# One decoder layer: stages that are not separated by clearing semaphores, an earlier gather, and a weighted sum on TensorE

### Which function is being tuned?

```python
mix = hybrid_mixer(h, ...)                       # in-projection, conv, scan, attention, out-projection
h = layer_norm(ALPHA * h + mix, ln1_g, ln1_b)
ffn = grouped_moe(h, router_w, router_b, w_gate, w_up, w_down)
ple = jax.nn.sigmoid(h @ ple_gate_w) * (p @ ple_w)
h = layer_norm(ALPHA * h + ffn + ple, ln2_g, ln2_b)

# grouped_moe: every token goes to 2 of 32 experts (both of one group of 4)
y_e = (silu(x_e @ w_gate[e]) * (x_e @ w_up[e])) @ w_down[e]
ffn[t] = gate[t, 0] * y[t, 0] + gate[t, 1] * y[t, 1]
```

### What was edited?

1. The clearing of all semaphores and the second barrier behind stages one and three are gone. The next stage waits for the stores that it reads; GpSimd clears the spent semaphores within `run_mix`.
2. `run_mix` stores the rows before gain and bias are applied; ScalarE's copies of the finished rows into `h` wait until the tile's store has landed. `x_gain` holds gain and bias, and the experts' stage applies them as it takes the turned rows out of PSUM: one half by two operations of VectorE, the other by eight of ScalarE (before: one copy of ScalarE for each half).
3. The first gather, the clearing of `xg` and the first load of the embedding's weights are issued in `run_mix`.
4. In the experts' stage TensorE turns the next expert's rows ahead of turning the hidden rows, not behind the embedding's products.
5. In `run_result` tiles 1 to 3 are summed by products with diagonal matrices that hold the gates; VectorE adds the sum to `h`. Tile 0 stays with VectorE. Gain and bias, spread over the partitions by TensorE, are copied to SBUF by ScalarE.
6. `p_in` and `parts` lie elsewhere, and the load of `p_in` is issued later.

```diff
@@ run_projection, ends of the engines' programs
-                act.wait_ge(conv_stored, 16 * (1 + CONV_PANELS))
...
-                for t in range(TT):
-                    pool.wait_ge(stored[t], 16 * (LAST + 1 - CONV_PANELS))
@@ run_mix, SyncE
+                sp.wait_ge(keep.xbc_stored, keep.xbc_stores)
                 sp.dma_start(xbc[:, XT:CT, :], src[:, 0:bc, :]).then_inc(xbc_here[0], 16)
...
+                for t in range(TT):
+                    sp.wait_ge(keep.z_stored[t], keep.z_stores)
                 sp.dma_start(z[:], scr.zT.rearrange("(i p) n -> p i n", p=P)).then_inc(z_here, 16)
...
+                    sp.dma_start(keep.x_gain[:, n], v[0].rearrange("(h p k) -> p h k", h=2, k=KG)).then_inc(p_here, 16)
...
                 for j in range(GU_CHUNKS):
                     gate_and_up(j)
                 for t in range(TT):
-                    sp.wait_ge(back_out, (t + 1) * (DK // 4))
-                    sp.dma_start(scr.h1[t * P:(t + 1) * P, :], h[:, t, :]).then_inc(h_stored, 16)
-                sp.wait_ge(h_stored, 16 * TT)
+                    sp.wait_ge(normed, t + 1)
+                    sp.dma_start(scr.h1[t * P:(t + 1) * P, :], h[:, t, :]).then_inc(h_stored[t], 16)
+                pg = keep.gain[:].rearrange("p a n -> p (a n)").rearrange("p (k n) -> p k n", n=UW)
+                sp.dma_start(pg, ple_gate_w[0].rearrange("(k p) n -> p k n", p=P)[:, :, 0:UW]).then_inc(keep.emb_here, 16)
+                sp.dma_start(keep.pw[:], ple_w[0].rearrange("(k p) n -> p k n", p=P)[:, :, 0:UW]).then_inc(keep.emb_here, 16)
@@ run_mix, ScalarE
                     act.wait_ge(turned_back, u + 1)
+                    if u % (DK // 4) == 0:
+                        act.wait_ge(h_stored[t], 16)
                     act.activation(h[:, t, cols], turn[u % 4][:], ACT.Copy).then_inc(back_out, 1)
@@ run_mix, GpSimd
+                for s in keep.spent:
+                    pool.sem_clear(s)
...
+                pool.memset(keep.xg[:], 0.0).then_inc(filled, 1)
...
+                for t in range(TT):
+                    pool.wait_ge(h_stored[t], 16)
+                pool.wait_ge(tokens_ready, 1)
+                pool.indirect_dma_start(out=keep.xg[:], out_offset=None, in_=scr.h1.rearrange("t (h c) -> (t h) c", h=2),
+                                        in_offset=bass.IndirectOffsetOnAxis(ap=keep.slot_token[:, 0:1], axis=0),
+                                        bounds_check=2 * SEQ - 1, oob_is_err=False).then_inc(keep.x_here, 16)
@@ run_moe
-        def x_from_psum(act, half, done):
-            own = xT[:].rearrange("p (h j k) n -> p j h k n", h=2, j=2)[:, half]
-            act.activation(own, turn[half][:, :].rearrange("p (k h n) -> p h k n", h=2, n=CAP), ACT.Copy).then_inc(done, 1)
+        def x_parts(half):
+            own = xT[:].rearrange("p (h j k) n -> p j h k n", h=2, j=2)[:, half]
+            gains = [keep.x_gain[:, n].rearrange("p h (j k) -> p j h k", j=2)[:, half] for n in range(2)]
+            return own, turn[half][:, :].rearrange("p (k h n) -> p h k n", h=2, n=CAP), gains
+
+        def x_by_vector(dve, done, count):
+            own, source, gains = x_parts(0)
+            every = (P, 2, KG // 2, CAP)
+            dve.tensor_tensor(own, source, gains[0].unsqueeze(3).broadcast_to(every), ALU.mult).then_inc(x_scaled, 1)
+            dve.wait_ge(x_scaled, count)
+            dve.tensor_tensor(own, own, gains[1].unsqueeze(3).broadcast_to(every), ALU.add).then_inc(done, 1)
+
+        def x_by_scalar(act, done):
+            own, source, gains = x_parts(1)
+            for h in range(2):
+                for kk in range(KG // 2):
+                    last = act.activation(own[:, h, kk], source[:, h, kk], ACT.Identity, bias=gains[1][:, h, kk:kk + 1],
+                                          scale=gains[0][:, h, kk:kk + 1])
+            last.then_inc(done, 1)
@@ run_moe, TensorE, one expert
                             hidden(pe, j).then_inc(gu_used, 1)
+                        pe.wait_ge(x_here, 16 * (e + 2))
+                        turn_x(pe, x_turned, free=e + 1)
                         pe.wait_ge(hid_out, 1 + e + 1)
                         pe.wait_ge(act_ready, e + 1)
                         turn_hidden(pe).then_inc(hid_turned, 1)
                         embedding(n, i)
-                        pe.wait_ge(x_here, 16 * (e + 2))
-                        turn_x(pe, x_turned, free=2 * e + 1)
@@ run_moe, ends of the engines' programs
-                for i in range(2):
-                    act.wait_ge(y_stored[i], STORED * (N_EXP // 2))
@@ run_result, TensorE
-                    last = pe.matmul(wide[:, j // 4, cols], k.ones[0:1, :], rows[0:1, j // 4, cols], start=True, stop=True)
-                last.then_inc(gain_ready, 1)
+                    pe.matmul(wide[:, j // 4, cols], k.ones[0:1, :], rows[0:1, j // 4, cols], start=True, stop=True).then_inc(spread_out, 1)
+                pe.wait_ge(weigh_ready, 2 * (TT - 1))
+                for t in range(1, TT):
+                    pe.wait_ge(copied, 4 if t % 2 else 8)
+                    if t >= 3:
+                        pe.wait_ge(summed, t - 1)
+                    for n in range(2):
+                        pe.wait_ge(y_here[n][t], 16)
+                    for j in range(4):
+                        cols = slice(j * PW, (j + 1) * PW)
+                        for n in range(2):
+                            last = pe.matmul(wide[:, (t + 1) % 2, cols], weigh[:, t - 1, n, :], y[n][:, t, cols], start=(n == 0), stop=(n == 1))
+                    last.then_inc(weighed, 1)
@@ run_result, ScalarE
+                for j in range(8):
+                    cols = slice((j % 4) * PW, (j % 4 + 1) * PW)
+                    act.wait_ge(spread_out, j + 1)
+                    act.activation(rows[:, j // 4, cols], wide[:, j // 4, cols], ACT.Copy).then_inc(copied, 1)
@@ run_result, VectorE
+                for t in range(1, TT):
+                    for n in range(2):
+                        dve.tensor_scalar(weigh[:, t - 1, n, :], k.ident[:], keep.gate[:, n, t:t + 1], None, ALU.mult).then_inc(weigh_ready, 1)
+
                 def add(t):
+                    if t:
+                        dve.wait_ge(weighed, t)
+                        dve.tensor_tensor(res[:, t, :], wide[:, (t + 1) % 2, :], res[:, t, :], ALU.add).then_inc(summed, 1)
+                        return
@@ decoder_layer
-        def clear_semaphores():
-            nc.clear_and_free_semaphores(taken)
-            nc.all_engine_barrier()
-            taken.clear()
```

More of the change, by code:

```diff
@@ L179, in run_projection @@
         skip_here, skip_spread = sem("skip_here"), sem("skip_spread")
-        taps_ready, conv_step, silu_done, conv_stored, passed_act = \
-            (sem(n) for n in ("taps_ready", "conv_step", "silu_done", "conv_stored", "passed_act"))
+        taps_ready, conv_step, silu_done, conv_stored = \
+            (sem(n) for n in ("taps_ready", "conv_step", "silu_done", "conv_stored"))
         dve_step = sem("dve_step")
@@ L212, in conv_count @@
             return 2 * CONV_TAPS * (t // 2 + 1) - 1 + t % 2
+        keep.z_stored, keep.z_stores = stored, 16 * (LAST + 1 - CONV_PANELS)
+        keep.xbc_stored, keep.xbc_stores = conv_stored, 16 * (1 + CONV_PANELS)
+        keep.pool_loads = [iq_here, heads_here]
         with nc.Block() as block:
@@ L874, in run_mix @@
             sem("mv_ready"), sem("var_ready"), sem("root_ready"), sem("rstd_ready"), sem("shift_ready")
-        normed, h_stored = sem("onormed"), sem("h_stored")
+        normed, h_stored = sem("onormed"), [sem(f"h_stored{t}") for t in range(TT)]
         rw = sb("router_sb", [P, DK, N_EXP])
@@ L962, in _ @@
                     sp.dma_start(turned_rows[n * DK:(n + 1) * DK, :], v[0].rearrange("(k c) -> k c", c=P)).then_inc(p_here, 16)
-                sp.dma_start(p_in[:], p[0, 0].rearrange("(t p) n -> p t n", p=P)).then_inc(p_here, 16)
+                    sp.dma_start(keep.x_gain[:, n], v[0].rearrange("(h p k) -> p h k", h=2, k=KG)).then_inc(p_here, 16)
                 sp.dma_start(rw[:], router_w.rearrange("(k p) n -> p k n", p=P)).then_inc(rw_here, 16)
                 sp.dma_start(rb_row[:], router_b.rearrange("(a n) -> a n", a=1)).then_inc(rw_here, 16)
-                for n in range(HALF + CH, OUT_CHUNKS):
+                for n in range(HALF + CH, HALF + CH + 2):
+                    chunk(n)
+                sp.wait_ge(x_added, TT)
+                sp.dma_start(p_in[:], p[0, 0].rearrange("(t p) n -> p t n", p=P)).then_inc(p_here, 16)
+                for n in range(HALF + CH + 2, OUT_CHUNKS):
                     chunk(n)
@@ L1453, in _ @@
                 link(dve.tensor_copy(ends[:], misc_bank[0:1, N_EXP:2 * N_EXP]))
-                tt(below[:], ends[:].unsqueeze(1).broadcast_to((1, MAX_OVER, N_EXP)),
+                tt(below, ends[:].unsqueeze(1).broadcast_to((1, MAX_OVER, N_EXP)),
                    numbers[:].unsqueeze(2).broadcast_to((1, MAX_OVER, N_EXP)), ALU.is_le)
```

(78 more changed lines are left out.)

70 lines of the change are left out of this document (36 added, 34 removed).

### What does the profiler show before the change?

The page is one execution under the profiler, slowest core; times in us unless marked ns, Lnnn a source line. Parts: engine busy times, 40 slices in busy tenths (PEclk is TensorE's granted clock), DMA queues, the critical chain, the costliest instruction groups (busy, mean ns, idle before and its releaser), DMA issues. The chain is left out here.

```text
span 2065.3 us, 23448 instructions
## 1 busy us (share of the span) xinstructions
PE 1907.4 (92%) x9103; PEld 1221.3 (59%) x9103; DVE 581.4 (28%) x1073; ACT 470.8 (23%) x770; POOL 109.0 (5%) x149
## 2 busy tenths in 40 slices
PE   7999999999999799996999998999989999999982
PEld 6777777877788677774545444454444544444440
DVE  3223335864565274754000000000000000000007
ACT  3223332223333454233111010110101101011013
POOL 0000000000000000000000000000000000000000
PEclk9999999999999999997999999999999999999995
DMA  6333333432333442536899999999999999999955
GB/s 240 102 113 112 112 112 105 149 106 88 132 132 122 176 141 72 179 116 265 366 418 417 428 417 428 427 419 427 418 427 428 417 427 418 426 428 416 427 213 244
DMA packets 113327, 568.55 MB, mean 275 GB/s; under 512 B 17876, under 2 KB 36992, under 8 KB 85632
## 3 DMA queue, kind: packets, MB, share of 16 engines
q1 hardware_dynamic: 95602, 524.91, 63.3%
q0 software_dynamic: 14864, 35.68, 4.7%
q10 hardware_dynamic: 2816, 7.37, 1.0%
HBM read 546.38 MB, written 38.83 MB: 283 GB/s over the span
## 5 line engine op out<-in xcount | busy, mean ns | idle before, releaser
L1539 PE MATMUL mbank<-gu,xT 128*64 128x512 f32 x2048 | 455.7, 602 | 32.3 <-DMA gu<-in_w_up 31.6
L1539 PEld LDWEIGHTS mbank<-gu,xT 128*64 128x64 f32 x2048 | 150.7, 139 | 332.6 <-issue 306.5
L312 PE MATMUL bank<-xhi,whi 128*128 128x512 f32 x704 | 283.6, 403 | 6.4 <-issue 5.3
L312 PE MATMUL bank<-xlo,whi 128*128 128x512 f32 x704 | 276.1, 392 | 0.0
L312 PE MATMUL bank<-xhi,wlo 128*128 128x512 f32 x704 | 275.7, 392 | 0.0
L1554 PE MATMUL mbank<-dn,hid_sb 128*64 128x512 f32 x1024 | 226.8, 595 | 0.0
L1653 PE MATMUL mbank<-gain,hT 128*128 128x256 f32 x1024 | 226.3, 379 | 0.0
L1653 PEld LDWEIGHTS mbank<-gain,hT 128*128 128x128 f32 x1024 | 192.4, 190 | 24.8
L567 DVE TENSOR_TENSOR wlo<-raw,whi 128x2048 fp32r<-128x2048 f32 x53 | 121.4, 2292 | 178.2 <-ACT whi L424 178.0
L1777 DVE TENSOR_TENSOR act_sig<-mbank,act_sig 128x256 f32<-128x256 f32 x32 | 13.6, 425 | 556.8 <-ACT act_sig L1731 556.8
L312 PEld LDWEIGHTS bank<-xhi,whi 128*128 128x128 f32 x704 | 133.1, 189 | 46.0 <-issue 19.8
(11 more groups left out here) (316 smaller groups left out, 1938.1 us busy)
## 6 DMA issues: line engine op xcount, KB each, us to landing
dn<-in_w_down SPq DMA_DIRECT2D x64, 2048.0 KB, 15.5
gu<-in_w_gate SPq DMA_DIRECT2D x64, 2048.0 KB, 17.8
gu<-in_w_up SPq DMA_DIRECT2D x64, 2048.0 KB, 22.3
raw<-in_w_in SPq DMA_DIRECT2D x52, 1024.0 KB, 5.0
raw<-in_w_out SPq DMA_DIRECT2D x16, 1024.0 KB, 5.2
gain<-in_ple_gate_w SPq DMA_DIRECT2D x8, 2048.0 KB, 16.6
fy<-scratch_yt SPq DMA_DIRECT2D x8, 1024.0 KB, 11.6
scratch_qkT<-stage POOLq DMA_DIRECT2D x16, 256.0 KB, 3.9
```

Source lines behind the costliest of these rows:

```text
L312: last = pe.matmul(acc[t][:], b[:, kk, cut], a[:, kt, :], start=first, stop=final)
L1539: last = pe.matmul(hid[side * CAP:(side + 1) * CAP, :], xT[:, kt, :], gu[j][:, side, kk, :], start=(kt == 0), stop=(kt == DK - 1))
```

### What were the times without the change?

| what | us |
| --- | --- |
| median of 3 (2068.08 to 2069.63) | 2068.19 |
| the profiled execution, its span | 2066.77, 2065.3 |
| TensorE busy | 1907.4 (92%) |
| VectorE, ScalarE busy | 581.4, 470.8 |
| mean DMA rate in most of the experts' stage | 417 to 428 GB/s |
| TensorE's pause between `run_projection` and `run_mix` | 9.64 |
| granted clock in it: 694 to 696, 696 to 698, 698 to 706 | 1.00, 0.69, 0.50 |
| last weights of the first expert issued | 924.6 |
| the longest landing of such weights | 22.5 |
| the selection complete (`sel`, L1412), slots' tokens complete (`slot_token`, L1445) | 947.9, 959.9 |
| last instruction of VectorE in the routing, first issue of SyncE behind it | 963.5, 964.0 |
| VectorE clears `xg` (L1769) | 964.6 to 965.5 |
| GpSimd issues the first gather (L1806) | 966.4 |
| the first expert's products start (L1539) | 975.8 |
| TensorE's last product of the experts, the last scatter issued | 2006.6, 2008.1 to 2009.1 |
| first transfer issued in `run_result`, its landing | 2016.4, 2018.5 |

### Faster or slower?

The edit cost 1.7% of the run time.

The kernel with the change takes 2104.19 us (median of 4, 2096.52 to 2106.64) against 2068.14 us: 1.0169 times the time of before, 95% interval 1.014 to 1.0198. It became slower by 36 us; that is under 2%, so in the classes of the forecast it counts as the same.

The account below looks back on a forecast made before the run. The kernel was taken as a chain of three stages with a seam at each end, the experts' stage bound by weight transfers. Gains of 7.5, 0.5 and 0.5 us gave 2068.2 - 8.5 = 2059.7 us; predicted 2059.5, range 2052 to 2065.

Parts of the forecast that it names:

- The experts' stage: Middle stage of three: transfer engines 99% or more busy, so the 0.7 us TensorE saves per expert is absorbed; no gain.
- The seams: Stage ends, summed for the forecast: gains of 7.5 us at the first, 0.5 at the second, 0.5 in the last stage.
- The first seam: Between first stage and `run_mix`: no clearing, TensorE starts 7 us earlier; clock staying up adds up to 2; counted 7.5 us.
- The second seam: From routing to experts' products: result stores queue behind the first expert's weights, giving back nearly all savings; 0.5 us gained.
- The last stage: `run_result`: spreading gains starts 7 us earlier, takes 14 us; first sum 9.2, VectorE 26.5; ends 2061.3 against 2061.0; counted 0.5 gain.
- smaller overlaps: In the last stage: an allowance of 0.5 us of gain on top of the 2061.3 against 2061.0 us.
- The strongest way to slower: In the last stage: clock stays at its lower level, each tile's products take 14 us, ending 18 us later at 2078 us.

### Why was the prediction wrong?

The main cause, outright: TensorE turns the next expert's rows right behind an expert's gate and up products, but the gather of these rows lands later than those products end. In the expert looked at, the gather is issued 3.0 us into products that last 13.9 us; it needs 14.2 us (median) to land beside the stream of weights. TensorE waited for it 67.1 us in 19 turns, and the experts' stage grew from 1030.7 to 1064.5 us. Of these 33.8 us, 13.1 are TensorE standing still longer than before, and 20.7 are the same operations taking longer, at a mean clock of 0.96 instead of 0.99. With the turn put back alone the kernel took 2073.2 us, with the early turn as the only change to the kernel before 2096.9 us, and with the early turn kept and the gather issued ahead of the scatter 2068.0 us.

Point by point:

- **The experts' stage. This is the step that failed by most.** The prediction said that the 0.7 us that TensorE saves per expert would be absorbed because the transfers are busy to 99% or more of every slice, and so put nothing here. (The share was 1.01 on average from 1100 to 1990 us and 0.93 from 976 to 1100 us.) The absorbing was mostly right: with the gather issued in time the stage was only 2.5 us shorter than before. But the prediction asked only what the move saves TensorE, not whether what it now asks for 9 us sooner is there. A wait put into the middle of the cycle used more than the slack: an expert with the wait took 36.06 us, one without 30.08, and the mean before was 32.2 (1030.7 / 32). The gains applied in this stage were put at nothing too; without them the stage was 3.2 us shorter.
- **The seams failed too.** Together they were forecast to gain 8.5 us. Measured, the three stretches around the experts' stage lost 5.3 us (2.7 gained, 2.9 and 5.1 lost). So the range of 2052 to 2065 us was not lost by the turn alone: with the turn put back the kernel took 2073.2 us, still above it.
- **The first seam.** Forecast: 7 us from leaving out clearing and its wait, and a clock that stays up. Measured: 2.7 us, and the clock fell (to 0.50 by 698 us). The price of a seam without clearing had been read off the routing's end, 0.5 us from VectorE's last instruction to SyncE's first, where GpSimd had nothing in flight. At the first seam 5.0 us passed from the end of GpSimd's last issue to TensorE's first product (7.9 before). The term was right in direction and mis-sized; why this block's end is the longer one stays open.
- **The second seam.** Forecast: 0.5 us gained, because the copies of the finished rows wait for stores that queue behind 8 MB of weights. The mechanism was right and its cost larger: ScalarE waited 10.6 us, the counts stood 9.8 us behind the ready selection (7 were forecast), and the tokens came 9.1 us later relative to the turning of the last tile. Taking the first rows out of PSUM with gain and bias, eight operations of ScalarE, made the first product wait 2.77 instead of 0.69 us, which the forecast left out. The stretch lost 2.9 us, which ate the first seam's gain.
- **The last stage.** Forecast: first transfer 3 us behind the last product, then 14 us of spreading, 9.2 us for the first sum, and 26.5 us of VectorE, together even (2061.3 against 2061.0), and still counted as a gain of 0.5 us "for smaller overlaps", which no row supports. Measured: the first transfer 8.4 us behind the last product (9.9 before), then 14.0, 9.3 and 25.8 us (2074.33 to 2100.15). Every duration held but the seam's, here 5.9 us from the end of GpSimd's last issue (2043.05) to SyncE's first (2048.94; 7.4 before). The stage lost 5.1 us, and about as much (4.4 to 5.4) in the three other kernels that had the new stage.
- **The strongest way to slower.** It was put at a clock that stays down in the last stage. The clock rose 4.5 us into the sums, as forecast; in the other three kernels with this stage it rose after 3.4 to 5.6 us, so the close match is partly luck. The way to slower that happened was not on the list.

The Trainium skill, page "DMA: Bandwidth & Descriptors", section "Rules for kernel authors", advises to issue a DMA early, compute, and wait on its semaphore late. By that rule this case's runs agree: with an issue 3 us into 13.9 us of work the transfer was late, with one a whole cycle ahead TensorE had no wait for it (2104.19 against 2067.95 us).

The same page of the Trainium skill, section "Anatomy of one DMA", fits a GpSimd transfer as 2.0 us plus its bytes over 436 GB/s; for the 0.27 MB that the first gather moved that is an estimate of 2.6 us. The trace shows 1 us more where the engines are otherwise idle (3.6 us for the gather in the routing) and far more beside the weights (14.2 us); the measurement decides.

### What carries over to other kernels?

Before a consumer is moved forward, take its input's issue and its time to landing from the rows of the loaded stage, and check that issue plus landing comes before the new position; a transfer that nobody waits for in the old trace is not free, it is only unasked for. Count more than the wait itself: here the waits grew by 13.1 us and the operations around them by 20.7 us, through the lower clock. "The stage is bound by transfers" says that saved engine time is worth little, not that added waits are. And take a seam's price from that seam's own rows: the cheap block end of the routing (0.5 us) was no measure for two others (5.0 and 5.9 us).

### What did the runs show of the hardware?

- The first gather, 0.27 MB moved, landed 3.6 us after its issue on otherwise idle transfer engines. The gathers of the experts' stage, 0.27 MB on average, needed 12.5 to 14.5 us (medians of five kernels) when issued right behind a scatter beside the stream of weights, and 10.4 us (9.8 to 11.3) when issued 15 us ahead of the scatter beside the same stream. The two differ in what GpSimd had in flight ahead of the gather; that this makes the difference was not isolated.
- A block's end without clearing took 5.0 and 5.9 us from the end of an issue of GpSimd, although no instruction of the program waited for that transfer there; the transfers landed after 2.3 and 4.0 us. At the routing's end after the change GpSimd had a gather in flight too (issued 967.17 to 968.30, landed after 3.6 us), and TensorE began at 971.26: 3.0 us behind that issue and 1.4 us behind VectorE's last instruction (969.83). So a transfer of GpSimd in flight does not by itself give the 5 to 6 us, and what does was not isolated.
- The products of one partition by 512 columns ran the full 14.0 us at the lower level of the clock (0.50, which is 1.2 GHz), before as well as after; the products of 128 partitions directly behind them reached the upper level (2.4 GHz) 4.5 us after they began, and 3.4 to 5.6 us in the three other kernels that had them.
